# Eight lower weight halves at the second mixer's group turns: from VectorE to GpSimd

## The edit

The eight subtractions leave VectorE's `ssm_conv`, and `turn_lower` with its two waits is gone. GpSimd's loop no longer leaves these units out, so it subtracts for every unit from the second mixer's first one on, in order; its wait for VectorE's subtractions, which kept the count in order, falls away.

```diff
@@ dve_mix2
                         dve.scalar_tensor_tensor(x, src, w, x, ALU.mult, ALU.add).then_inc(S("xbc_conv"), 1)
-                if two < 2:
-                    turn_lower(TURN_UNITS[2 * g + two])
-
-            def turn_lower(u):
-                at_u = u - MIX_FIRST
-                dve.wait_ge(*at_count("split_hi", SPLIT_1 + at_u + 1))
-                dve.wait_ge(*at_count("split", SPLIT_1 - FIRST + at_u))
-                dve.tensor_tensor(ring_r[:, u % RING, :], ring[:, u % RING, :], hi_unit(u).bitcast(F32), ALU.subtract).then_inc(S("split"), 1)
@@ block.gpsimd
             for u in range(MIX_FIRST, FFN_FIRST + 3):
-                if u in TURN_UNITS:
-                    continue
                 at_u = u - MIX_FIRST
                 if u == FFN_FIRST + 1:
                     pool.wait_ge(*at_count("norm_ffn2_added", KD - 2))
                 pool.wait_ge(*at_count("split_hi", SPLIT_1 + at_u + 1))
-                if u - 1 in TURN_UNITS:
-                    pool.wait_ge(*at_count("split", SPLIT_1 - FIRST + at_u))
                 pool.tensor_tensor(ring_r[:, u % RING, :], ring[:, u % RING, :], hi_unit(u).bitcast(F32), ALU.subtract).then_inc(S("split"), 1)
```

## What the kernel has to compute

```python
def mixer_sublayer(h, w_in, ...):
    proj = h @ w_in
    conv_in, z, xbc, dt_raw, g_conv, g_ssm = jnp.split(proj, splits, axis=-1)
    a_half, b_half = jnp.split(conv_in, 2, axis=-1)
    u = causal_depthwise_conv(a_half * jax.nn.sigmoid(b_half), conv_dw_w, conv_dw_b)   # 31 taps
    y_conv = jax.nn.silu(layer_norm(u, conv_ln_w, conv_ln_b)) @ w_conv_out
    xbc = jax.nn.silu(causal_depthwise_conv(xbc, ssm_conv_w, ssm_conv_b))              # 4 taps
    xs, bm, cm = jnp.split(xbc, ...)
    y = ssd_chunked_scan(xs_f, dt, a, bm_f, cm_f) + d_skip[:, None] * xs_f
    y = rms_norm_by_group(y * jax.nn.silu(z)) * ssm_norm_w
    y_ssm = y @ w_ssm_out
    return (jax.nn.sigmoid(g_conv) * y_conv + jax.nn.sigmoid(g_ssm) * y_ssm) @ w_out
```

## Baseline

| what | before |
|---|---|
| median of 3 runs | 1784.1 us (1783.0 to 1785.71) |
| the profiled execution | 1792.03 us, span 1790.3 us |
| mean granted TensorE clock | 0.979 |
| TensorE matmul, busy | 1700.7 us, 95% of the span |
| VectorE, busy | 937.9 us, 52% |
| ScalarE, busy | 614.2 us, 34% |
| GpSimd, busy | 739.7 us, 41% |
| GpSimd's subtractions in the second mixer (L3741) | 80 from one home of upper halves, mean 2610 ns; 16 from another, mean 2749 ns |
| VectorE's subtractions (L2570) | 8, from 1214 to 1225 ns |

### Its profile

How to read it: one execution, slowest core, us unless ns; L and a number is a source line. 1 busy time by engine, 2 the same in 40 slices (tenths; PEclk the granted TensorE clock), 3 DMA queues, 4 the chain that set the end, 5 groups by cost and what they waited for, 6 DMA issues and landing times. The chain is left out here.

```text
span 1790.3 us, 26802 instructions
## 1 busy us (share of the span) xinstructions
PE 1700.7 (95%) x10814; PEld 1274.1 (71%) x10814; DVE 937.9 (52%) x1373; ACT 614.2 (34%) x1074; POOL 739.7 (41%) x364
## 2 busy tenths in 40 slices
PE   7999899899997888999999999999999999999998
PEld 4878578877333334778777777677887688888887
DVE  6686787654010114576878879465558522222112
ACT  4342642632332125334544544565222300011000
POOL 0442156441110112143323232333454388888884
PEclk9999899999999999999999999999999999999999
DMA  8825234456999996122122222113566233233331
GB/s 311 343 87 165 82 106 135 145 201 244 361 421 425 425 420 253 65 86 91 62 81 71 83 71 71 55 63 130 182 242 260 65 111 100 94 94 95 105 106 71
DMA packets 69126, 294.38 MB, mean 164 GB/s; under 512 B 9475, under 2 KB 9475, under 8 KB 56592
## 3 DMA queue, kind: packets, MB, share of 16 engines
q1 hardware_dynamic: 62528, 275.84, 42.7%
q10 hardware_dynamic: 2160, 8.91, 1.2%
q0 software_dynamic: 4320, 7.93, 1.2%
HBM read 286.56 MB, written 18.09 MB: 170 GB/s over the span
## 5 line engine op out<-in xcount | busy, mean ns | idle before, releaser
L3741 POOL TENSOR_TENSOR lo_ring<-ring,hi_ring 128x1024 fp32r<-128x1024 f32 x80 | 208.7, 2610 | 332.0 <-ACT hi_ring L2956 329.9
L3015 PE MATMUL bank<-h_lo,hi_ring 128*128 128x512 f32 x648 | 252.3, 389 | 0.0
L3015 PE MATMUL bank<-arena 64*64 64x64 f32 (+7 forms) x1736 | 199.8, 367 | 32.0 <-DMA arena<-weights_dram 25.3
L3015 PE MATMUL bank<-mix_h_hi,lo_ring 128*128 128x512 f32 x576 | 224.4, 390 | 0.0
L3015 PEld LDWEIGHTS bank<-arena 128*64 128x64 f32 (+2 forms) x1736 | 100.2, 148 | 118.4 <-issue 108.2
L3015 PE MATMUL bank<-mix_h_hi,hi_ring 128*128 128x512 f32 x416 | 164.6, 396 | 5.4 <-DVE arena L2552 1.6
L2552 DVE SCALAR_TENSOR_TENSOR arena<-bank,col,arena 128x511 f32<-128x511 f32 (+14 forms) x240 | 156.5, 724 | 0.0
L2956 ACT ACTIVATE hi_ring<-ring 128x1024 fp32r<-128x1024 f32 x86 | 91.3, 1063 | 146.9 <-PE bank L3015 146.9
L3015 PEld LDWEIGHTS bank<-h_lo,hi_ring 128*128 128x128 f32 x648 | 121.6, 188 | 25.5
L3015 PE MATMUL bank<-ffn_h_hi,lo_ring 128*128 128x512 f32 x352 | 137.0, 389 | 0.0
L3015 PEld LDWEIGHTS bank<-mix_h_hi,lo_ring 128*128 128x128 f32 x576 | 108.2, 188 | 22.3 <-issue 0.7
(11 more groups left out here) (485 smaller groups left out, 3896.1 us busy)
## 6 DMA issues: line engine op xcount, KB each, us to landing
ring<-weights_dram SPq DMA_DIRECT2D x200, 512.0 KB, 3.5
arena<-weights_dram SPq DMA_DIRECT2D x61, 1024.0 KB, 24.0
arena<-mod_weights_dram SPq DMA_DIRECT2D x54, 512.0 KB, 4.8
late<-mod_weights_dram SPq DMA_DIRECT2D x42, 512.0 KB, 4.3
ring<-weights_dram SPq DMA_DIRECT2D x15, 1024.0 KB, 26.3
hT<-weights_dram SPq DMA_DIRECT2D x10, 1024.0 KB, 27.7
late<-weights_dram SPq DMA_DIRECT2D x5, 1024.0 KB, 27.9
xT<-x_dram SPq DMA_DIRECT2D x4, 1024.0 KB, 6.9
```

What stands on the lines that cost most here:

```text
L3015: return pe.matmul(out, lhsT, rhs, start=start, stop=stop, skip_group_check=True)
L3741: pool.tensor_tensor(ring_r[:, u % RING, :], ring[:, u % RING, :], hi_unit(u).bitcast(F32), ALU.subtract).then_inc(S("split"), 1)
```

## Timing with the edit

The kernel now needs 0.82% more time.

| what | before | after |
|---|---|---|
| median of 5 runs | 1784.45 us (1783.0 to 1789.45) | 1803.99 us (1792.04 to 1806.53) |
| ratio, 95% interval | 1 | 1.0082 [1.0058, 1.0106] |
| the profiled execution | 1792.03 us, span 1790.3 us | 1792.04 us, span 1790.4 us |
| VectorE busy | 937.9 us | 945.9 us |
| GpSimd busy | 739.7 us | 773.2 us |

The kernel became slower by 0.82%, 14.6 us of 1784.45, by the ratio of the table; the two medians lie 19.5 us apart, because the changed kernel's times spread over 14.5 us where those of before spread over 6.5 us. It was forecast slower by 30 us, so about half to two thirds of that came.

The account below looks back on a forecast made before the run. The prediction took the kernel as bound by TensorE, busy 95% of the span; no gain from the removed VectorE work and 31 us of stalls at four turns gave 1814 us, between 1801 and 1822.

Parts of the forecast that it names:

- No gain from a lighter VectorE: Second mixer: removing eight VectorE subtractions of 1.23 us and a 6.70 us wait gains nothing, except about 1 us at the last turn.
- The price of a lost turn: Group turns: TensorE stalls 6.4 us at the first, 5 and 7.6 at the second and third, 13 at the last.
- GpSimd stood still as long as VectorE ran: At the turns: GpSimd's 2.4 us subtraction is held through VectorE's SBUF-only steps, read from 6.40 - 4.05 = 2.35 us.
- The sum: TensorE's stalls at all four group turns, the last counted as 12 us more than now: 31 us in all.
- The strongest way to the other side: At the turns: GpSimd gets through between VectorE's instructions, TensorE loses only today's 1 us wait: 1783 us; within 0.2% given 5%.

## Afterwards

### Why the prediction was half right

**The main cause.** The kernel is slower because GpSimd's lower halves at a group turn sometimes come late. GpSimd's subtraction and VectorE's convolution steps, which read two operands from SBUF, do not run side by side: either a step of 0.74 us is stretched to 2.9 us while the subtraction takes its 2.4 us, or the steps keep their length and the subtraction took 13.14 us. When GpSimd loses like this, it stands behind a whole run of VectorE's steps, and TensorE runs dry. In the two traces of the changed kernel TensorE waited 3.53 us at one turn, and 2.40, 3.50 and 6.17 us at three turns; with VectorE made to wait for GpSimd the waits came to 0.2 us and the time was that of the kernel before (ratio 1.0, 0.9988 to 1.0013); with GpSimd made to lose at all four turns they came to 29.8 us and the kernel took 37.3 us more.

**No gain from a lighter VectorE: right.** The forecast counted no gain for taking the subtractions off VectorE. In the kernel in which VectorE waits for GpSimd, its steps took 16.3 us in place of 12.0 at two turns and the time did not change; that VectorE is late there does not hold TensorE up.

**The price of a lost turn: right, but for the first.** The forecast was a stall of 6.4, 5, 7.6 and 13 us at the four turns, 31 us net of a wait that was there before. With GpSimd sent behind all eighteen steps at each turn, TensorE waited 7.19, 3.82, 6.19 and 12.63 us, 29.8 us in all, 28.8 net. Left to itself the changed kernel waited 3.53 or 3.50 us at the second turn and 6.17 us at the third, when GpSimd lost there, but only 2.40 us at the first, where the forecast had GpSimd held across a pause of 1 us in VectorE's steps: it got in during that pause. At the last turn, the dearest, neither trace of that kernel has a wait for it.

**What failed: "GpSimd stood still as long as VectorE ran".** The sum took it as sure that GpSimd loses at each turn, from two encounters that it had lost (6.40 and 6.88 us for a subtraction of 2.4 us). The first of them was at the same turn and the same distance, 0.08 us ahead of VectorE's first step, at which GpSimd won in the first trace of the changed kernel (2.39 us). Over the two traces of that kernel TensorE was kept waiting at four turns of eight. When GpSimd wins, one VectorE step takes 2.9 us in place of 0.74 and TensorE does not wait. So the term of the sum was the price of losing where it should have been the price times the chance of losing: beside a median of 1786.64 us for the kernel before, the kernel in which GpSimd is made to lose at all four turns took 37.3 us more, and the changed kernel 16.8 us more.

The other outcome stood in the trace of before. This is VectorE's timeline there, with the same instruction once beside a GpSimd subtraction that had begun at 890.00 us and once alone:

```profile
891.28 1.98 DVE L2625 TENSOR_TENSOR arena<-arena,rstd 128x384 f32<-128x384 f32 x1
...
898.95 0.56 DVE L2625 TENSOR_TENSOR arena<-arena,rstd 128x384 f32<-128x384 f32 x1
```

1.98 us in place of 0.56: here VectorE was the one held, and the GpSimd subtraction beside it took 2.84 us. So the trace of before already showed that either engine can be the one that stands still.

**What was missing: the clock.** The prediction had no term for it. Right after the gaps TensorE ran at a granted clock of 0.50 to 0.57 for about 4 us. Where GpSimd was made to lose, 9 matmuls behind a gap took 4.00 us in place of 2.04, about 2 us a gap: that kernel was 37.3 us slower, with 28.8 us of waiting. The two misses have opposite signs, and the first is the larger.

**The strongest way to the other side**, GpSimd getting in between VectorE's instructions so that every half is in time (1783 us), is what happened at four turns of eight in the two traces; in the trace of the kernel in which VectorE waits, TensorE waited 0.2 us in all.

**Against the Trainium skill.** The Trainium skill, page "SBUF — State Buffer", section "Who interferes with whom", says that a VectorE instruction with two SBUF inputs contends with a GpSimd instruction that reads SBUF. The Trainium skill, page "SBUF — State Buffer", section "Summary: rules for kernel authors", says that of two such instructions the second one to issue blocks fully until the first finishes. The traces agree on who contends: VectorE's taps with one operand in a PSUM bank leave a GpSimd subtraction at 2.4 us, the steps with both operands in SBUF do not. They agree too where GpSimd wins: one step waits. Where GpSimd loses they differ: it is not let in when the first VectorE instruction has finished, but stands still through the seventeen steps that are left and the four group-scaling instructions behind them (15.80 us for 2.4 us of work), and the measurement decides. Nor does the earlier start settle it: 0.08 us ahead of VectorE's first step, GpSimd took 6.40 and 10.98 us in two traces and 2.39 us in a third.

**What stays open** is what decides who gets in. No run tried it.

### What to carry to other kernels

When work moves between VectorE and GpSimd, list the runs of VectorE instructions with two SBUF operands near it, and price both outcomes: a few microseconds on VectorE if GpSimd gets in, the whole run on GpSimd if it does not. If the loser feeds the bottleneck, bound the loss with a wait on the engine that has slack: here VectorE's waits for GpSimd, at most six steps apart, brought back all of the loss within the interval (ratio 1.0, 0.9988 to 1.0013). Where the outcome is open, one profile shows one draw; take a second one and look at the spread of the times before explaining a difference of spans.

### What the runs showed that I had not expected

The same start does not give the same outcome. These are two encounters in the first trace of the changed kernel: at the second and at the third turn GpSimd started 0.40 and 0.41 us after the start of the VectorE step in progress (the first of the two steps in each VectorE row).

```profile
903.07 1.41 DVE L2562 SCALAR_TENSOR_TENSOR late<-arena,col,late 128x512 f32<-128x512 f32 x2
903.47 13.14 POOL L3729 TENSOR_TENSOR lo_ring<-ring,hi_ring 128x1024 fp32r<-128x1024 f32 x1 [3.02 <-ACT hi_ring L2948]
```

```profile
1009.37 3.56 DVE L2562 SCALAR_TENSOR_TENSOR arena<-arena,col 128x512 f32<-128x512 f32 x2
1009.78 2.60 POOL L3729 TENSOR_TENSOR lo_ring<-ring,hi_con 128x1024 fp32r<-128x1024 f32 x1 [3.04 <-ACT hi_con L2948]
```

In the first GpSimd took 13.14 us, in the second 2.60 us, and the two VectorE steps took 1.41 and 3.56 us. The same turn in two executions shows it too: at the third turn GpSimd started 1.07 us after VectorE's first step in both traces of the changed kernel, and took 2.60 us in one and 15.80 us in the other. Having lost once, GpSimd did not get in at the next boundaries between VectorE's steps either.
